# Layer two's keys turned by squares and transfers, its attention steps moved by some pieces, and the gate's sigmoid in another tile

**Profile.** One profiled execution on the slowest core, in us unless ns is written; L12 is line 12 of the kernel. 1 busy time (PEld: TensorE's weight loads), 2 busy tenths in 40 slices (PEclk: granted clock), 3 DMA queues, 4 the chain that ended last, 5 costly groups with the idle time before them and its releaser, 6 DMA issues.

```text
span 1160.3 us, 15528 instructions
## 1 busy us (share of the span) xinstructions
PE 1142.2 (98%) x5274; PEld 952.9 (82%) x5274; DVE 746.6 (64%) x795; ACT 591.0 (51%) x669; POOL 233.3 (20%) x475
## 2 busy tenths in 40 slices
PE   9979999999999999999989999999999999999998
PEld 8858888888888888888878888888888888888887
DVE  6546556556465656578887885456676666657873
ACT  6546456546456553545444456455554545434641
POOL 1221420250222210002427772530000000000000
PEclk9989999999999999999999999999999999999999
DMA  9865775675676696457677787775546575763671
GB/s 307 271 182 168 208 219 165 181 225 172 184 215 182 194 322 206 150 159 242 210 260 240 225 256 221 227 217 170 166 154 182 165 232 179 254 200 114 197 252 53
DMA packets 126587, 235.67 MB, mean 203 GB/s; under 512 B 13856, under 2 KB 16160, under 8 KB 126032
## 3 DMA queue, kind: packets, MB, share of 16 engines
q1 hardware_dynamic: 110176, 209.74, 58.6%
q0 software_dynamic: 16368, 25.37, 6.8%
HBM read 216.71 MB, written 4.19 MB: 190 GB/s over the span
## 4 chain that ended last, share of the span: by engine, by line
PE 83%; DVE 6%; DMA 5%; ACT 2%; POOL 2%; issue 1%; SPq 0%; ACTq 0%; DVEq 0%
PE acc L1184 26%; PE acc L1186 25%; PE acc L1185 25%; PE aux L1218 2%; DMA raw<-in_w_in_a 2%; DVE w_lo L746 2%; DMA raw<-in_w_ple_gate 2%; POOL heads L430 1%; ACT w_hi L478 1%; DMA heads<-big 1%; PE aux L1211 1%; PE aux L1244 1%; DVE stage L942 1%; POOL stage L430 1%; PE aux L1258 1%
## 5 line engine op out<-in xcount | busy, mean ns | idle before, releaser
L746 DVE TENSOR_TENSOR w_lo<-raw,w_hi 128x1024 fp32r<-128x1024 f32 x388 | 470.7, 1223 | 352.5 <-ACT w_hi L478 352.3
L478 ACT ACTIVATE w_hi<-raw 128x1024 fp32r<-128x1024 f32 x388 | 408.5, 1058 | 436.9 <-PE acc L1186 362.6
L1184 PE MATMUL acc<-w_hi,act 128*128 128x512 f32 x1548 | 608.6, 393 | 0.1
L1186 PE MATMUL acc<-w_hi,act 128*128 128x512 f32 x1548 | 603.6, 390 | 0.0
L1185 PE MATMUL acc<-w_lo,act 128*128 128x512 f32 x1548 | 603.2, 390 | 0.0
L1186 PEld LDWEIGHTS acc<-w_hi,act 128*128 128x128 f32 x1548 | 290.9, 188 | 61.7
L1184 PEld LDWEIGHTS acc<-w_hi,act 128*128 128x128 f32 x1548 | 291.4, 188 | 59.1 <-DVE act L761 0.4
L1185 PEld LDWEIGHTS acc<-w_lo,act 128*128 128x128 f32 x1548 | 291.4, 188 | 58.9
L430 POOL DMA_DIRECT2D heads<-big x192 | 94.1, 498 | 286.2 <-DVE big L767 242.5
L430 POOL DMA_DIRECT2D heads<-v_or_z x64 | 31.3, 498 | 51.9 <-DVE v_or_z L767 39.0
L430 POOL DMA_DIRECT2D stage<-v_or_z x48 | 23.6, 501 | 71.4 <-DVE v_or_z L984 70.3
(11 more groups left out here) (155 smaller groups left out, 655.9 us busy)
## 6 DMA issues: line engine op xcount, KB each, us to landing
raw<-in_w_in_a SPq DMA_DIRECT2D x124, 512.0 KB, 3.9
raw<-in_w_ple_gate SPq DMA_DIRECT2D x64, 512.0 KB, 4.4
raw<-in_w_in_b SPq DMA_DIRECT2D x64, 512.0 KB, 4.6
raw<-in_w_kv SPq DMA_DIRECT2D x64, 512.0 KB, 3.7
raw<-in_w_out_a SPq DMA_DIRECT2D x32, 512.0 KB, 4.5
raw<-in_w_out_b SPq DMA_DIRECT2D x32, 512.0 KB, 4.8
heads<-big POOLq DMA_DIRECT2D x192, 32.0 KB, 3.4
heads<-in_ln_rows POOLq DMA_DIRECT2D x4, 1024.0 KB, 7.2
```

Source lines behind the costliest of these rows:

```text
L478: nc.scalar.activation(w_hi[:, r], raw[:, r % RAWS], ACT.Copy).then_inc(hi_ready, 1)
L746: nc.vector.tensor_tensor(w_lo[:, r], raw[:, r % RAWS], w_hi[:, r].bitcast(F32), ALU.subtract) \
L1184: nc.tensor.matmul(dst, hi, w_hi[:, r, i], start=begin, stop=False)
L1186: mm = nc.tensor.matmul(dst, lo, w_hi[:, r, i], start=False, stop=end)
```

**Starting point.**

- median of 3 runs: 1161.54 us (1159.44 to 1164.15)
- profiled execution: 1162.06 us, span 1160.3 us
- busy, share of the span: PE 98%, VectorE 64%, ScalarE 51%, GpSimd 20%
- pitch of a 512-column matmul on PE at full clock: 0.227 us, so 2.72 us for a piece of 12
- granted clock at 596.10 to 600.00 us, right after a wait of 3.1 us: 0.59 of full speed
- granted clock at 78.00 to 82.00 us, right after a wait of 8.4 us: 0.58
- granted clock over layer two's groups, 771 to 975 us: 1.00

**Reference program.**

```python
def stick_breaking_layer(x, w_in, w_out):
    q, k, v, z = jnp.split(x @ w_in, 4, axis=-1)
    o = stick_breaking_attention(split_heads(q), split_heads(k), split_heads(v))
    return (merge_heads(o) * jax.nn.silu(z)) @ w_out

def shared_kv(x, ln_g, ln_b, w_kv, pos):
    xs = layer_norm(x, ln_g, ln_b)
    k, v = jnp.split(xs @ w_kv, 2, axis=-1)
    k = rope(split_heads(k), pos)
...
def moba_layer(x, w_in, w_out, k, v, k_mean, pos):
    q, z = jnp.split(x @ w_in, 2, axis=-1)
    o = moba_attention(rope(split_heads(q), pos), k, v, k_mean)
    return (merge_heads(o) * jax.nn.silu(z)) @ w_out

def reference(...):
    for i in range(DEPTH):
        ...  # y = the layer's mixer
        x = layer_norm(DEEPNORM_ALPHA * x + y, ln_g[i], ln_b[i])
        x = x + (p[i] @ w_ple[i]) * jax.nn.sigmoid(x @ w_ple_gate[i])
    return x
```

**Patch.** Three things change. In layer two a group's rotated keys are turned by squares: VectorE transposes them, 16 transfers carry them into the place of the group's used queries, and ScalarE and VectorE read them from there; the TensorE transposes go. There the scores stand behind pieces 0 and 1 of the next chunk, the turn of the probabilities behind pieces 3 and 4, the weighing behind 5 and 6, with the steps of the other engines moved along. In layer one's first group the turns of the queries' and keys' squares, and the copies between them, stand some steps earlier. In layer one's gate the sigmoid is written to the tile from which the result's squares leave, and no longer to the one into which they are carried, and the steps that read the squares stand later.

```diff
     return ap.rearrange("p (b h t c) -> p t h b c", b=NS, h=HG, t=TT)
+def used_queries(g):
+    return big0[:, g * HT:(g + 1) * HT] if isinstance(g, int) else big0[:, bass.ts(g, HT)]
...
 q_turned = sem("dve_q_turned")
+k_turned = sem("dve_k_turned")
...
 last_product = sem("dve_last_product")
-kT_psum = sem("pe_kT_psum")
...
     for c in range(G):
+        if 0 < c < G - 1:
+            pool.wait_ge(act_ready, S_X2 + c)
...
     pool.wait_ge(qT_ready, 2 * G)
-    with pool.Fori(0, G) as g:
+    for g in range(G):
...
         nc.gpsimd.tensor_copy(qT[:, :, 0:P], quarter(q_all, g)[:, :, 0:P]).then_inc(q_group_ready, 1)
-    pool.wait_ge(q_group_ready, G)
-    pool.wait_ge(q_lo, 2 * G)
+        pool.wait_ge(q_group_ready, g + 1)
+        pool.wait_ge(q_lo, g + G + 1)
+        exchange(k_turned, g + 1, used_queries(g), kT_flat, k_moved)
+    pool.wait_ge(kT_ready, 2 * G)
+    pool.wait_ge(k_lo, 2 * G)
...
     def k_copies_b(k):
-        act.wait_ge(kT_psum, k - (G - 1))
-        nc.scalar.activation(kT[:, :, 0:P], aux_kt[1][:, :, 0:P], ACT.Copy).then_inc(kT_ready, 1)
-        nc.scalar.activation(k1_parts[:, 0], aux_kt[1], ACT.Copy).then_inc(k_hi, 1)
+        act.wait_ge(k_moved, k * MOVED + MOVED)
+        k_x = squares(used_queries(k - G))
+        nc.scalar.activation(by_square(kT[:, :, 0:P]), k_x[:, 0::TT], ACT.Copy).then_inc(kT_ready, 1)
+        nc.scalar.activation(by_square(k1_parts[:, 0]), k_x, ACT.Copy).then_inc(k_hi, 1)
...
     pieces(0, 0)
-    pieces(PC, 0, after_k(0))
+    pieces(PC, 0, {3: [lambda: q_copies(0)]})
...
         if layer == 0 and not isinstance(c, int):
-            act.wait_ge(act_ready, c + S_X2)
-        nc.scalar.activation(stage_tn, acc_of(parity), ACT.Sigmoid).then_inc(sig_ready, 1)
+            act.wait_ge(x2_moved, c * MOVED)
+        nc.scalar.activation(stage_tn if layer else v_or_z[:, :, :], acc_of(parity), ACT.Sigmoid) \
+            .then_inc(sig_ready, 1)
...
         with act.Fori(1, G - layer) as c:
-            pieces(c * PC + n, n, ({6: [lambda: x2_hi(c - 1)]} if layer == 0 else {})
-                   | {PC - 1: [lambda: sigmoid_gate(layer, c, c % 2)]})
+            pieces(c * PC + n, n, {PC - 1: [lambda: sigmoid_gate(layer, c, c % 2)]
+                                   + ([lambda: x2_hi(c - 1)] if layer == 0 else [])})
...
     pieces(N_KV, N_KV, {5: [lambda: silu_z(2 * G - 1, quarter(sz_all, G - 1)), lambda: queries_hi_b(G)]})
-    def after_v_b(k, n):
-        return {2: [lambda: k_copies_b(k)], 4: [lambda: softmax_exp(k, 0)],
-                5: [lambda: softmax_exp(k, 1)], 7: [lambda: values_hi_b(k, n + PC)]}
-    def after_k_b(k):
-        return {0: [lambda: probsT_copies(k, 0)], 1: [lambda: probsT_copies(k, 1)],
-                4: [lambda: gated_hi(k, k - G)]}
+    def after_v_b(k):
+        return {7: [lambda: k_copies_b(k)]}
+    def after_k_b(k, n):
+        return {1: [lambda: softmax_exp(k, 0)], 2: [lambda: values_hi_b(k, n), lambda: softmax_exp(k, 1)],
+                3: [lambda: probsT_copies(k, 0)], 4: [lambda: probsT_copies(k, 1)],
+                7: [lambda: gated_hi(k, k - G)]}
...
         n = g * (2 * PC) + (N_KV + PC)
-        pieces(n, N_KV, after_v_b(g + G, n))
-        pieces(n + PC, N_KV, after_k_b(g + G) | {5: [lambda: queries_hi_b(g + (G + 1))]})
-    pieces(N_OUT[1] - PC, N_KV, after_v_b(2 * G - 1, N_OUT[1] - PC))
-    out_ple_gate(1, after_k_b(2 * G - 1))
+        pieces(n, N_KV, after_v_b(g + G))
+        pieces(n + PC, N_KV, after_k_b(g + G, n + PC))
+        queries_hi_b(g + (G + 1))
+    pieces(N_OUT[1] - PC, N_KV, after_v_b(2 * G - 1))
+    out_ple_gate(1, after_k_b(2 * G - 1, N_OUT[1]))
...
     dve.wait_ge(consts_done, 12)
-    pieces(0, 0, squares_end(0, 0, qn))
-    pieces(PC, 0, k_steps(0, PC))
+    pieces(0, 0, {3: [lambda: turn_squares(PC, 0, qn)]})
+    pieces(PC, 0, {4: [lambda: queries_lo(0)], 6: [lambda: turn_squares(2 * PC, 1, kn)]})
...
         dve.wait_ge(ple_evac, G * (layer + 1) - layer)
-        nc.vector.tensor_tensor(stage_tn, stage_tn, columns(ple[layer], c), ALU.mult).then_inc(chunk_evac, 1)
+        gate = stage_tn if layer else v_or_z[:, :, :]
+        nc.vector.tensor_tensor(gate, gate, columns(ple[layer], c), ALU.mult).then_inc(chunk_evac, 1)
...
         dve.wait_ge(x1_ready, e + 1)
-        nc.vector.tensor_tensor(r, r, stage_tn, ALU.add).then_inc(x2_ready, 1)
+        nc.vector.tensor_tensor(r, r, gate, ALU.add).then_inc(x2_ready, 1)
...
             for c in range(1, G):
-                pieces(c * PC + n, n, {5: [lambda: gain_and_offset(0, c)], 6: [lambda: x2_lo(c - 1)],
-                                       PC - 1: [lambda: add_ple(0, c, c < G - 1)]})
+                pieces(c * PC + n, n, {4: [lambda: gain_and_offset(0, c)],
+                                       PC - 1: [lambda: add_ple(0, c, c < G - 1)]},
+                       before={0: [lambda: x2_lo(c - 2)]} if c >= 2 else None)
...
     pieces(N_Q, N_Q, {2: [last_x2_lo, lambda: find_shift(1), lambda: normalise_x2(0)],
-                      4: [lambda: turn_normed(0)]} | q_end(0, 0))
+                      4: [lambda: turn_normed(0)]} | q_end(0, 0), before={0: [lambda: x2_lo(G - 2)]})
...
         pieces(c * PC + N_Z, N_Z, z_end(c, c % 2))
+    def turn_keys(k):
+        dve.wait_ge(roped, k + 1)
+        nc.vector.transpose(turned_squares(kT_flat), turned_rows(roped_rows)).then_inc(k_turned, 1)
     def k_end(n, g):
-        return {PC - 1: [lambda: rotate(n + PC, 0),
-                         lambda: rotate_end(g + G, g * 2 + (C_KV + 1))]}
+        return [lambda: rotate(n + PC, 0), lambda: rotate_end(g + G, g * 2 + (C_KV + 1)),
+                lambda: turn_keys(g + G)]
...
         dve.wait_ge(k_hi, k + 1)
-        nc.vector.tensor_tensor(k1_parts[:, 1], aux_kt[1], k1_parts[:, 0].bitcast(F32),
-                                ALU.subtract).then_inc(k_lo, 1)
+        nc.vector.tensor_tensor(by_square(k1_parts[:, 1]), squares(used_queries(k - G)),
+                                by_square(k1_parts[:, 0]).bitcast(F32), ALU.subtract).then_inc(k_lo, 1)
...
                                 ALU.subtract).then_inc(weights_lo, 1)
-    def after_v_b(k, n):
-        return {2: [lambda: keys_lo_b(k)],
-                4: [lambda: row_max(k, 0)], 5: [lambda: row_max(k, 1), lambda: divide(k, 0)],
-                6: [lambda: divide(k, 1)],
-                7: [lambda: values_lo_b(k), lambda: evacuate_v(n, 1, v_or_z)]}
-    def after_k_b(k):
-        return {0: [lambda: probs_lo(k, 0)], 1: [lambda: probs_lo(k, 1)],
-                4: [lambda: gate_group(k, k - G, quarter(sz_all, k - G)),
+    def after_v_b(k):
+        return {7: [lambda: keys_lo_b(k)]}
+    def after_k_b(k, n, end=()):
+        return {1: [lambda: row_max(k, 0)],
+                2: [lambda: row_max(k, 1), lambda: divide(k, 0),
+                    lambda: values_lo_b(k), lambda: evacuate_v(n - PC, 1, v_or_z)],
+                3: [lambda: divide(k, 1), lambda: probs_lo(k, 0)], 4: [lambda: probs_lo(k, 1)],
+                7: [lambda: dve.wait_ge(pv_done, k * 2 + 2), *end,
+                    lambda: gate_group(k, k - G, quarter(sz_all, k - G)),
                     lambda: gated_lo(k, k - G, (k - G) + S_OUT[1])]}
-    pieces(N_KV, N_KV, {5: [lambda: queries_lo_b(G)]} | k_end(N_KV, 0))
+    pieces(N_KV, N_KV, {5: [lambda: queries_lo_b(G)], PC - 1: k_end(N_KV, 0)})
...
         n = g * (2 * PC) + (N_KV + PC)
-        pieces(n, N_KV, after_v_b(g + G, n))
-        pieces(n + PC, N_KV, after_k_b(g + G) | {5: [lambda: queries_lo_b(g + (G + 1))]}
-               | k_end(n + PC, g + 1))
+        pieces(n, N_KV, after_v_b(g + G))
+        pieces(n + PC, N_KV, after_k_b(g + G, n + PC, k_end(n + PC, g + 1)))
+        queries_lo_b(g + (G + 1))
     n = N_OUT[1] - PC
-    pieces(n, N_KV, after_v_b(2 * G - 1, n))
-    out_ple_gate(1, after_k_b(2 * G - 1))
+    pieces(n, N_KV, after_v_b(2 * G - 1))
+    out_ple_gate(1, after_k_b(2 * G - 1, N_OUT[1]))
...
     ple_and_gate(0)
-    def k_turn_b(k):
-        pe.wait_ge(roped, k + 1)
+    def query_scores(k, b):
         pe.wait_ge(gated, k)
-        transposes(roped_rows, aux_kt[1], kT_psum)
-    def query_scores(k, b):
...
         chunk(c * PC + N_Q, N_Q, act1, c % 2, c + C_Q)
-    def after_v_b(k):
-        return {2: [lambda: k_turn_b(k)], 4: [lambda: query_scores(k, 0)],
-                5: [lambda: query_scores(k, 1)]}
     def after_k_b(k, v_chunk):
-        return {0: [lambda: probs_turn(k, 0)], 1: [lambda: probs_turn(k, 1)],
-                3: [lambda: weigh_values(k, 0, v_chunk, v1_parts, v_or_z, w1_parts)],
-                4: [lambda: weigh_values(k, 1, v_chunk, v1_parts, v_or_z, w1_parts)]}
+        return {0: [lambda: query_scores(k, 0)], 1: [lambda: query_scores(k, 1)],
+                3: [lambda: probs_turn(k, 0)], 4: [lambda: probs_turn(k, 1)],
+                5: [lambda: weigh_values(k, 0, v_chunk, v1_parts, v_or_z, w1_parts)],
+                6: [lambda: weigh_values(k, 1, v_chunk, v1_parts, v_or_z, w1_parts)]}
...
```

(4 more changed lines are left out.)

**After the run.** Change in run time: +2.8%.

The changed kernel takes 1194.72 us (1192.55 to 1195.11, 4 runs) against 1160.74 us for the kernel before (4 runs): ratio 1.0284, 95% interval 1.0258 to 1.031. It is 34 us slower. The profiled execution's span is 1192.9 us against 1160.3.

The account below looks back on a forecast made before the run. TensorE was taken to bound the kernel, busy for 98% of the span. The terms summed as 1161.5 - 12.6 + 17.6 + 6.8 + 7 = 1180 us, range 1164 to 1192.

Parts of the forecast that it names:

- The savings: Start, layer one's gate and layer two's transposes: shorter waits, less half clock and 3.6 us of transposes gone, together -12.6 us.
- The waits for probabilities: Layer two: row maximum behind a split needing piece 1, so TensorE waits 4.4 us in each of four groups, +17.6 us.
- The waits for keys: Layer two's groups two to four: keys ready at 26.8 us where TensorE wants them at 24.5, +7 us in all.
- The low clock: Layer two's four groups: about 1.7 us of low clock behind each wait for probabilities, +6.8 us.

Follow-up runs that it names:

- both layer-two placements mended: The changed kernel with row maximum and exponentials in their own scores' steps and key transfers not waiting for the next queries' low parts: 1161.9 us.

**Why the prediction had the direction right and the size too small.**

I had forecast 1180 us, at most 1192; measured were 1194.7.

The main cause of the 34 us: the change puts two results that TensorE needs behind steps of in-order queues that cannot run in time. TensorE, which had no wait in layer two's groups before, waits eight times there, 32.3 us, at a lower granted clock behind seven of these waits. With the row maximum and the exponentials put into the steps of their own scores, and nothing else altered but the divisions that follow them, the kernel took 1168.2 us: this placement alone costs 26.5 us. With the keys turned on TensorE as before, their copies in an earlier step, and the rest of the change kept, it took 1178.5 us: the keys' new way costs 16.2 us. With layer one's parts of the change alone it took 1151.9 us, 9.2 below the kernel before, so layer two's part costs 42.8 us. 26.5 + 16.2 = 42.7 is all of it, as closely as these runs can tell: the kernel before itself measured 1160.2 to 1161.1 us beside them.

Point by point:

- **The savings: right.** I had counted 4.2 us at the start, 4.8 at the gate and 3.6 for the removed transposes, 12.6 together. Layer one's parts alone saved 9.2 us; the forecast for them was 9.0. The first group's key wait fell from 8.4 to 3.0 us with the change, and the gate's 3.1 us wait is gone. The transposes' 3.6 us is still the rows' figure of before and was not measured by itself.
- **The waits for probabilities: right.** I had argued that the row maximum stands behind a split (the rounding of a weight piece on ScalarE and VectorE) that needs piece 1, so that probabilities come 4.4 us late in each of four groups. They came 4.28 us late, 17.1 us against 17.6. Where the maximum stood in its own score's step, TensorE's order being the same, these waits were zero.
- **The waits for keys: the direction right, the size half.** I had 7 us in groups two to four and none in the first; they took 15.2 us. The step that failed: I asked when the transfers would land and not when the copies behind them could run, and put the queue in front of the copies at nothing. The copies stand behind the split that needs piece 7 of the values' chunk. That split, the copies and the low parts take over 4 us, where TensorE has one piece of 2.72 us before the scores. This is why the first group, whose transfers start early, waits 1.44 us. In the later groups that split was late itself, for want of weights: in group two it began at 858.47 us, some 3 us after piece 7 was used, and the copies followed it at 859.43; the last group's had waited for a transfer of weights that took 9.49 us. The weights were late because ScalarE stood 7.51 us in front of the gating, against 2.54 before, and split nothing; this is read from the trace, and no run moved the gating alone. I also took a landing of some 4 us for the keys' transfers, the low end of what I had named; group two's last took 5.98 us and landed at 859.19, 0.24 us ahead of the copies. So a shorter landing alone would not have let them begin sooner there, and the runs do not part landing and weights further. With the transfers freed from the next queries' low parts the waits fell only to 9.2 us and the kernel took 1186.0 us; with the copies one step earlier on top, and the row maximum mended, they were 4.1 us and it took 1154.7 us.
- **The low clock: the price of one wait about right, three waits left out.** I had put 1.7 us behind each of the four probability waits, 6.8 us, and nothing behind the keys' waits. Layer two's part costs 42.8 us; its waits are 32.3 and the transposes saved 3.6, so 14.1 us are left. The granted clock over the 8 us behind each wait accounts for 13.2 of them: 1.5 to 2.6 us behind each of seven waits. Over the first 4 us it was 0.59 behind the keys' 4.43 us, 0.61 and 0.50 behind two of the probabilities' 4.28 us, and 1.00 only behind the first keys' 1.44 us. The clock has two levels, 2.4 GHz and 1.2 GHz; at the lower a 512-column matmul's pitch was 0.43 us instead of 0.23. The Trainium skill, "TensorE: Matmul & The Clock Gate", section "HAM oscillation — how this bites in real kernels", tells of a matmul loop whose long wait in every turn makes every turn start at the low clock, so that the return is paid each time. The trace agrees, with 0.50 to 0.62 over the 4 us behind each wait of 4.08 us and more.

The two mis-sized terms make up the miss: 8.2 us of key waits and 7.3 us of clock are 15.5, and 1180 + 15.5 is 1195.5, against 1194.7 measured.

What TensorE was spared is small beside what replaced it. Eight transposes cost it about 0.9 us a group. The way by squares costs it nothing, but takes a VectorE transpose, 16 transfers (13.3 us from the first issue to the last landing in group two) and reads in square order. The Trainium skill, "VectorE: DVE Perf Modes", section "The three transpose paths", says that VectorE turns 32 by 32 blocks separately and not a whole 128 by 128 tile; the trace agrees, since each group's keys need 16 transfers of 32 KB to put the blocks in place.

**What to carry to other kernels.**

Where steps are put behind paced work in an in-order queue, a step's earliest start is the pace of the item ahead of it and not the arrival of its input: for each result that the bottleneck engine waits for, add up from that item, through every engine's queue, and compare with when it is wanted. Work taken off the bottleneck engine pays only if its longer way fits into the slack; here 3.6 us of transposes were given for a way that made TensorE wait 15.2 us, and even with both placements mended and the copies one step earlier the kernel took 1154.7 us, against 1151.9 with layer one's parts alone. A step moved behind another must also be priced for the queue that it holds up: the gating, put behind the rotation, held ScalarE for 7.51 us and with it the stream of weights. And each wait of the bottleneck engine is to be priced with the low clock behind it, which here added about 14 us to 32.3.

**What the runs showed of the hardware that I had not expected.**

Waits of nearly the same length were followed by different clocks. With both layer-two placements mended, a key wait of 2.36 us was followed by full clock over the next 4 us, one of 2.40 us by 0.69 and one of 3.41 us by 0.65 (stretch, length, busy PE, PEld, DVE, ACT, POOL, PEclk, DMA share, GB/s):

```profile
851.17:855.17 4.00, 4.00 (x23) 3.51 (x24) 2.71 (x4) 0.78 (x5) 0.00 (x0) 1.00 0.97 341
903.49:907.49 4.00, 4.00 (x18) 3.37 (x19) 2.70 (x4) 0.79 (x5) 0.00 (x0) 0.69 0.93 321
958.42:962.42 4.00, 4.00 (x17) 3.42 (x18) 2.71 (x4) 0.71 (x5) 1.96 (x3) 0.65 0.74 252
```

What decides between them stays open. The transfers between partitions also took longer to land than their like elsewhere: a median of 4.8 us for the keys' 32 KB transfers and 3.2 to 3.7 us for the queries' and gates' of the same size, in one and the same run. Those of layer one's result took 4.8 us too; why was not tried. In group two they ran beside the weights that had been held back, with 301 GB/s moved and a DMA busy share of 1.00 (850 to 854 us).
